# Two strips of 64 columns for the first two token groups of the expert matmuls, in place of four strips of 32

## What was changed

For the first two groups, `up` uses one stationary tile of 64 columns (both groups) in two strips of 64; a strip multiplies two quarters of the hidden columns, in four pieces of 448. `down` does the same with two strips of 512 output columns each. The third group, in experts that have one, keeps the tile of 32 in four strips and the widths as they were. ScalarE and VectorE read the sums of the first two groups with another access pattern and the same number of elements.

```diff
--- before.py
+++ after.py
@@ -539,6 +539,16 @@
             for j in range(STRIPS):
                 engine.wait_ge(strip_used[j], count)
 
+        WIDE, WIDE_COLS, THIRD_GROUP = 2 * STRIP, PART // 2, 2
+
+        def wide_sums(g):
+
+            return ps[:, 2 * g:2 * g + 2, 0:WIDE_COLS]
+
+        def wide_rows(g):
+
+            return e_h[:, g * PART:(g + 1) * PART].rearrange("p (b n) -> p b n", b=2)
+
         def group_sums(g):
             return ps[:, 2 * g:2 * g + 2, :].rearrange("p b n -> p (b n)")[:, 0:PART]
 
@@ -1359,6 +1369,15 @@
                                 pe.wait_ge((in_act, in_dve)[g], held(pe, n + 1))
                             if first_unit == M_W3 and k == 0:
                                 pe.wait_ge(silu_ready, g_base + (g + 1))
+                            if g < 2:
+                                for b in range(2):
+                                    for s in range(2):
+                                        ins = pe.matmul(ps[s * WIDE:(s + 1) * WIDE, 2 * g + b, 0:WIDE_COLS], in_x[:, k, 0:WIDE],
+                                                        ring_cols(first_unit + k, (2 * s + g) * PART + b * WIDE_COLS, WIDE_COLS),
+                                                        start=k == 0, stop=k == KD - 1, tile_position=(0, s * WIDE))
+                                        if g == many - 1 or k == KD - 1:
+                                            ins.then_inc(strip_used[2 * b + s], 1)
+                                continue
                             for b, (at, wide) in enumerate(PIECES):
                                 for j in range(STRIPS):
                                     ins = pe.matmul(ps[j * STRIP:(j + 1) * STRIP, 2 * g + b, 0:wide],
@@ -1431,51 +1450,20 @@
 
                 def down():
 
-                    def cols_of_block(block, j):
-
-                        if block == PAIR:
-                            return j // 2 * HALF_COLS, HALF_COLS
-                        return j * DOWN_COLS, DOWN_COLS
-
-                    def block_product(block, r, strip, j, u):
-
-                        g = j % 2 if block == PAIR else 2
-                        at, wide = cols_of_block(block, j)
-                        a = g * PART + r * P + strip * STRIP
-                        c0 = r * D + at - (u - M_W2) % 2 * HALF_RUN
-                        return pe.matmul(ps[j * STRIP:(j + 1) * STRIP, out_bank(n, block), 0:wide], hT[:, a:a + STRIP], ring_cols(u, c0, wide),
-                                         start=strip == 0 and r == 0, stop=strip == STRIPS - 1 and r == RUN - 1,
-                                         tile_position=(0, j * STRIP))
-
-                    if not (static and n == 0):
-                        pe.wait_ge(out_ready, held(pe, outs_before(n)))
-                    pe.wait_ge(token_ready, min(n + 2, E) if static else held(pe, n + 1))
-                    final = blocks_of(n) - 1
-                    for strip in range(STRIPS):
-                        u = M_W2 + 2 * strip
-                        landed(u)
-                        for block in range(blocks_of(n)):
-                            if strip == 0:
-                                pe.wait_ge(hT_ready, g_base + (2, 3)[block])
-                            for r in range(MID_ROW):
-                                for j in range(STRIPS):
-                                    ins = block_product(block, r, strip, j, u)
-                                    if j >= STRIPS // 2 and block == final and r == MID_ROW - 1:
-                                        ins.then_inc(strip_used[j], 1)
-                        landed(u + 1)
-                        for block in range(blocks_of(n)):
-                            for j in range(STRIPS):
-                                ins = block_product(block, MID_ROW, strip, j, u if j < STRIPS // 2 else u + 1)
-                                if j < STRIPS // 2 and block == final:
-                                    ins.then_inc(strip_used[j], 1)
-                        for block in range(blocks_of(n)):
-                            for r in range(MID_ROW + 1, RUN):
-                                if static and n == E - 1 and strip == STRIPS - 1 and r > MID_ROW + 1:
-                                    pe.wait_ge(last_landed[r - MID_ROW - 2], 16)
-                                for j in range(STRIPS):
-                                    ins = block_product(block, r, strip, j, u + 1)
-                                    if block == final and r == RUN - 1:
-                                        ins.then_inc(strip_used[j], 1)
+                    def third_row(r, strip):
+
+                        for j in range(STRIPS):
+                            u = M_W2 + 2 * strip + (r > MID_ROW - (j >= STRIPS // 2))
+                            a = THIRD_GROUP * PART + r * P + strip * STRIP
+                            c0 = r * D + j * DOWN_COLS - (u - M_W2) % 2 * HALF_RUN
+                            ins = pe.matmul(ps[j * STRIP:(j + 1) * STRIP, 6 + THIRD, 0:DOWN_COLS], hT[:, a:a + STRIP],
+                                            ring_cols(u, c0, DOWN_COLS), start=strip == 0 and r == 0,
+                                            stop=strip == STRIPS - 1 and r == RUN - 1, tile_position=(0, j * STRIP))
+                            if r in (RUN - 1, MID_ROW - (j >= STRIPS // 2)):
+                                ins.then_inc(strip_used[j], 1)
+
+                    def after_strip(strip):
+
                         if strip == 0 and static and 0 < n < E - 1:
                             scatter(n, n - 1, False)
                         if strip == STRIPS - 2 and static and n + 1 < E:
@@ -1484,6 +1472,46 @@
                             for i in range(TT):
                                 for h in range(2):
                                     rows_to_sum(n, i, h)
+
+                    def wide_row(r, strip):
+
+                        for h in range(2):
+                            u = M_W2 + 2 * strip + (r > MID_ROW - h)
+                            marked = final == PAIR and r in (RUN - 1, MID_ROW - h)
+                            a = strip % 2 * PART + r * P + strip // 2 * WIDE
+                            c0 = r * D + h * HALF_COLS - (u - M_W2) % 2 * HALF_RUN
+                            wide = HALF_COLS // 2 if marked else HALF_COLS
+                            for i, at in enumerate(range(0, HALF_COLS, wide)):
+                                ins = pe.matmul(ps[h * WIDE:(h + 1) * WIDE, out_bank(n, PAIR), at:at + wide], hT[:, a:a + WIDE],
+                                                ring_cols(u, c0 + at, wide), start=strip == 0 and r == 0 and at == 0,
+                                                stop=strip == STRIPS - 1 and r == RUN - 1 and at + wide == HALF_COLS, tile_position=(0, h * WIDE))
+                                if marked:
+                                    ins.then_inc(strip_used[2 * h + i], 1)
+
+                    if not (static and n == 0):
+                        pe.wait_ge(out_ready, held(pe, outs_before(n)))
+                    pe.wait_ge(token_ready, min(n + 2, E) if static else held(pe, n + 1))
+                    final = blocks_of(n) - 1
+                    for strip in range(STRIPS):
+                        u = M_W2 + 2 * strip
+                        landed(u)
+                        third = final == THIRD
+                        if strip == 0:
+                            pe.wait_ge(hT_ready, g_base + 2)
+                        for r in range(MID_ROW):
+                            wide_row(r, strip)
+                        if third and strip == 0:
+                            pe.wait_ge(hT_ready, g_base + 3)
+                        for r in range(MID_ROW if third else 0):
+                            third_row(r, strip)
+                        landed(u + 1)
+                        for r in range(MID_ROW, RUN):
+                            if static and n == E - 1 and strip == STRIPS - 1 and r > MID_ROW + 1:
+                                pe.wait_ge(last_landed[r - MID_ROW - 2], 16)
+                            wide_row(r, strip)
+                        for r in range(MID_ROW, RUN if third else MID_ROW):
+                            third_row(r, strip)
+                        after_strip(strip)
                     if not (static and n + 1 < E):
                         scatter(n, n, True)
 
@@ -1891,7 +1919,10 @@
 
                 def silu(g):
                     strips_past(act, u_base + (past(M_W1 + KD - 2, many) + g + 1))
-                    act.activation(e_h[:, g * PART:(g + 1) * PART], group_sums(g), ACT.Silu).then_inc(silu_ready, 1)
+                    if g < 2:
+                        act.activation(wide_rows(g), wide_sums(g), ACT.Silu).then_inc(silu_ready, 1)
+                    else:
+                        act.activation(e_h[:, g * PART:(g + 1) * PART], group_sums(g), ACT.Silu).then_inc(silu_ready, 1)
 
                 def turned(g):
```

(4 more changed lines are left out.)

## The program it belongs to

```python
def moe_swiglu(x, w_router, b_router, w1, w3, w2):
    b, s, d = x.shape                       # 1, 256, 1024
    t = x.reshape(b * s, d)
    logits = jnp.dot(t, w_router) + b_router
    top_val, top_idx = lax.top_k(logits, TOP_K)          # TOP_K = 2
    top_w = jax.nn.softmax(top_val, axis=-1)
    gates = jnp.sum(jax.nn.one_hot(top_idx, N_EXPERTS) * top_w[..., None], axis=1)
    out = jnp.zeros_like(t)
    for e in range(N_EXPERTS):                           # 8
        he = jax.nn.silu(t @ w1[e]) * (t @ w3[e])        # 1024 x 3584 each
        out = out + gates[:, e:e + 1] * (he @ w2[e])     # 3584 x 1024
    return out.reshape(b, s, d)
```

## The kernel as it stood

| | |
|---|---|
| median of 3 runs | 1203.63 us |
| profiled execution | 1204.8 us, span 1203.0 us |
| PE busy | 1169.0 us (97%), 10764 instructions |
| PEld busy | 655.2 us (54%) |
| DVE, ACT, POOL busy | 348.7, 262.6, 58.6 us |
| TensorE clock granted, mean | 0.997 |
| HBM traffic | 417.45 MB read, 349 GB/s over the span; 422 to 437 GB/s in most slices after 390 us |
| chain that ended last | PE 87%, DMA 7%, ACT 2%, DVE 2% |
| of the chain, by line | L1364 (up) 37%, L1446 (down) 18% |

### One profiled run, no edit

How to read it: one execution, slowest core, us unless ns; L and a number is a source line. 1 busy time by engine, 2 the same in 40 slices (tenths; PEclk the granted TensorE clock), 3 DMA queues, 4 the chain that set the end, 5 groups by cost and what they waited for, 6 DMA issues and landing times.

```text
span 1203.0 us, 23798 instructions
## 1 busy us (share of the span) xinstructions
PE 1169.0 (97%) x10764; PEld 655.2 (54%) x10765; DVE 348.7 (29%) x605; ACT 262.6 (22%) x396; POOL 58.6 (5%) x114
## 2 busy tenths in 40 slices
PE   8999999999999999999999999999999798999998
PEld 7888888888997444433334434344443232444332
DVE  6977876667995001001001100100100010010000
ACT  6785344335781010000000001000000000000000
POOL 5401300000001000000000000000000000000000
PEclk9999999999999999999999999999999999999999
DMA  7559665554149999999999999999999999999995
GB/s 246 186 173 319 209 202 178 200 182 141 57 178 426 426 422 392 388 431 426 429 427 423 433 427 426 429 426 429 427 430 426 429 426 429 429 423 434 422 426 210
DMA packets 66360, 419.23 MB, mean 348 GB/s; under 512 B 4626, under 2 KB 39055, under 8 KB 50384
## 3 DMA queue, kind: packets, MB, share of 16 engines
q1 hardware_dynamic: 64240, 414.21, 84.6%
q0 software_dynamic: 2016, 3.46, 0.8%
HBM read 417.45 MB, written 2.10 MB: 349 GB/s over the span
## 4 chain that ended last, share of the span: by engine, by line
PE 87%; DMA 7%; ACT 2%; DVE 2%; issue 1%; POOL 0%; SPq 0%; DVEq 0%; ACTq 0%
PE ps L1364 37%; PE ps L1446 18%; DMA w_pair<-in_moe_w_dram 7%; PE ps L1102 7%; PE ps L819 5%; PE ps L821 5%; PE ps L820 5%; PE ps L1107 3%; PE ps L1392 1%; ACT expert_h L1898 1%; PE ps L1379 1%; PE ps L1347 1%; PE ps L1402 0%; DMA residual<-in_x_dram 0%; PE ps L1385 0%
## 5 line engine op out<-in xcount | busy, mean ns | idle before, releaser
L1364 PE MATMUL ps<-w_pair,expert_in 128*32 128x512 f32 (+1 forms) x4480 | 431.2, 543 | 12.2 <-DMA w_pair<-in_moe_w_dram 10.2
L1364 PEld LDWEIGHTS ps<-w_pair,expert_in 128*32 128x32 f32 x4480 | 160.0, 110 | 274.3 <-issue 258.1
L1446 PE MATMUL ps<-w_pair,expert_h 128*32 128x512 f32 (+1 forms) x2016 | 183.6, 522 | 5.3 <-ACT expert_h L1898 5.3
L1942 DVE TENSOR_TENSOR w_lo<-w_raw,w_hi 128x2048 fp32r<-128x2048 f32 (+2 forms) x63 | 127.5, 2050 | 34.6 <-ACT w_hi L1516 34.5
L1446 PEld LDWEIGHTS ps<-w_pair,expert_h 128*32 128x32 f32 x2016 | 70.7, 110 | 113.3 <-issue 101.3
L1102 PE MATMUL ps<-act_both,w_hi 128*128 128x512 f32 x352 | 122.4, 396 | 0.0
L1516 ACT ACTIVATE w_hi<-w_raw 128x2048 fp32r<-128x2048 f32 (+2 forms) x62 | 104.4, 1718 | 2.6 <-DMA w_raw<-in_mla_w_kvb_dram 1.6
L2526 DVE TENSOR_TENSOR expert_h<-expert_h,ps 128x896 f32<-128x896 f32 x20 | 21.7, 1087 | 275.1 <-PE ps L1364 275.1
L1107 PE MATMUL ps<-act_both,w_lo 128*128 128x256 f32 x352 | 91.3, 280 | 0.0
L2487 DVE COPY slot_gate<-ps 128x2 f32<-128x2 f32 x8 | 1.3, 159 | 259.2 <-PE ps L1332 259.2
L1898 ACT ACTIVATE expert_h<-ps 128x896 f32<-128x896 f32 x20 | 17.9, 918 | 255.9 <-PE ps L1379 255.9
(11 more groups left out here) (386 smaller groups left out, 1292.1 us busy)
## 6 DMA issues: line engine op xcount, KB each, us to landing
w_pair<-in_moe_w_dram SPq DMA_DIRECT2D x59, 3584.0 KB, 35.4
w_pair<-in_moe_w_dram SPq DMA_DIRECT2D x42, 1792.0 KB, 12.6
w_raw<-in_ffn_w_dram SPq DMA_DIRECT2D x33, 1024.0 KB, 5.5
w_ring<-in_moe_w_dram SPq DMA_DIRECT2D x16, 1792.0 KB, 31.9
w_raw<-in_lru_w_in_dram SPq DMA_DIRECT2D x8, 1024.0 KB, 5.2
w_ring_low<-in_moe_w_dram SPq DMA_DIRECT2D x8, 896.0 KB, 23.5
w_ring_high<-in_moe_w_dram SPq DMA_DIRECT2D x8, 896.0 KB, 31.0
w_ring_high<-in_moe_w_dram SPq DMA_DIRECT2D x7, 1024.0 KB, 37.5
```

Source lines behind the costliest of these rows:

```text
L1364: ins = pe.matmul(ps[j * STRIP:(j + 1) * STRIP, 2 * g + b, 0:wide], in_x[:, k, g * STRIP:(g + 1) * STRIP], ring_cols(first_unit + k, j * P ...
L1446: return pe.matmul(ps[j * STRIP:(j + 1) * STRIP, out_bank(n, block), 0:wide], hT[:, a:a + STRIP], ring_cols(u, c0, wide), start=strip == 0 ...
L1942: dve.tensor_tensor(w_lo[s][:, 0:w], raw[s][:, 0:w], w_hi[h][:, 0:w].bitcast(F32), ALU.subtract).then_inc(lo_ready, 1)
```

## Timing with the edit

New time over old: 1.0091, so slower.

| | before | after |
|---|---|---|
| median | 1204.31 us (4 runs) | 1215.49 us (4 runs) |
| profiled execution, span | 1204.8 us, 1203.0 us | 1214.83 us, 1213.1 us |
| PE busy, instructions | 1169.0 us, 10764 | 1191.8 us, 7948 |
| chain: PE, DMA | 87%, 7% | 94%, 0% |

The kernel became slower by 11 us: the ratio is 1.0091, with a 95% interval from 1.0079 to 1.0102. It runs 2816 fewer matmul instructions and takes longer over them.

What follows compares the result with a forecast made beforehand. TensorE streaming and DMA at full rate were taken as close limits in the expert stage; 19 us of shape changes less about 11 absorbed leaves 8 us, so 1211 us, 8 in 10 between 1200 and 1228.

Steps and rivals of the forecast that it cites:

- The bound: Expert stage: TensorE at 4.52 or 3.04 us a unit, close to DMA's 4.29 us; a TensorE gain brings 3 us at most.
- the streaming isn't shortened: First two groups, each k: same 3 us with 16 instructions two abreast instead of 32 four abreast; the halved loads were hidden already.
- The number of changes: Experts with three groups: `up` goes to 32 columns and back in 16 units, `down` four times per strip; 48 each, 192 in all.
- The price: TensorE, each change of tile shape: about 0.15 us from the trace, perhaps 0.1 us among column strips, 19 us in all.
- The figure from the row: Two identity matmuls in the last expert: 0.19 + 0.11 us over the usual pace, read as about 0.15 us for a change.
- What is absorbed: Added TensorE work hidden in the 10 us of weight waits between 895 and 1000 us and a little more: about 11 us.
- the prediction's own second sum: Whole kernel, at 0.15 us for each change of shape: 29 - 11, or 1222 us.
- The way to the other side: Changes between column strips hidden like loads; TensorE gains the hundredth by which it misses its pace, 1201 us; faster 0.12.
- The worse case: Tile of 64: loads of 64 columns show up between two strips; no size or chance of its own given.

## Afterwards

### Why the time came out higher, and where the prediction was right or wrong

The main cause: in the four experts with three token groups TensorE goes back and forth between the stationary tile of 64 columns and the tiles of 32, 48 times in an expert and 192 times in all, and each change of shape costs it about 0.14 us. With the same instructions in another order, the third group first in every other row block, which has 48 changes fewer, the kernel took 1209.9 us instead of 1215.5; with 112 more it took 1231.6; with the tile of 64 kept only where no third group follows it took 1202.9, as fast as before, and TensorE's work for a pair of experts, read where nothing waits, was 197.8 us, beside 197.3 before and 204.0 after.

The bound was named rightly. The prediction set the time that TensorE takes for a unit of weights, 4.52 us with three groups and 3.04 with two, beside the 4.29 us in which DMA brings one, and concluded that added work on TensorE would show once it had used up the waits for weights. After, TensorE never waits for weights and DMA still moves 428 GB/s.

That the streaming isn't shortened was right. The 8 row blocks of w3 in an expert with two groups take 24.25 us with the tile of 64 and took 24.21 with four strips of 32. Half the instructions and half the weight loads were worth nothing, since the loads had been hidden behind the matmuls and two strips abreast on 64 tokens stream as many columns as four abreast on 32.

The number of changes was right to a few, and they are the cost. (Three of the 48 in an expert lead to matmuls on the whole array, to which the kernel before changes as well.) The price was the term that was mis-sized. The prediction read 0.15 us from the identity matmuls of the last expert, then allowed that a change among column strips costs less, "say 0.1 us: 19 us in all". The runs show about 0.14 us: TensorE's work grew by 26.8 us where 19 were forecast, and in kernels that differ only in the order of the instructions 12 or 28 changes more in a pair of experts cost 0.143 to 0.146 us each. The figure from the row was nearer than the discount on it, for which there was no row.

What is absorbed was mis-sized as well, and partly made up for it: the prediction took 11 us and the runs show 16.3. It counted the 10 us of waits between 895 and 1000 us and little else. Two things were left out, a gap of 2.0 us at 780 us and the lower clock behind the waits: behind 5.24 us without work the granted clock was 0.50 (940 to 942 us), and 64 instructions took 7.81 us instead of 6.22. The mean clock of 0.98 from 895 to 1000 us and from 1000 to 1105, where it was 1.00 before that, pointed at it. So 19 - 11 = 8 us was forecast and 26.8 - 16.3 = 10.5 us is the sum, beside 11 us measured. The 1211 us forecast lies 4.5 us under the 1215.5 measured, in the range. With the 0.15 us of the row and the 16.3 us that were really absorbed, 192 changes would have given 28.8 - 16.3 = 12.5 us, 1216 us; the prediction's own second sum, 29 - 11 or 1222 us, missed by what is absorbed.

The way to the other side (changes hidden like weight loads) is refuted. The first load on the new shape starts 0.70 us after the end of the one before, together with the first matmul on it, where the gap between loads on one shape is 0.23 to 0.30 us and they run during the matmul before. The worse case, loads of 64 columns that show between two strips, is refuted too by the 24.25 us beside 24.21.

The Trainium skill, TensorEngine Tiling (Array Packing), Key Properties, says that "Changing tiling mode (not just tile) drains the TensorE". The trace agrees in that matmuls on the new shape start 0.1 us later than the pace, on all strips at once; the whole price here is the 0.14 us above. Whether the whole array must be empty or only the columns under the new tile stays open: the run that gave the matmuls on the tile of 64 in an order with one strip ahead of the other moved it by 0.06 us only.

### What to carry to other kernels

Count the changes of tile shape along TensorE's instruction stream before mixing shapes, and put all work of one shape together: here the price is about 0.14 us each time, and halving the blocks (16 instructions to 8) doubled what was paid. Wider stationary tiles in fewer strips saved 2816 instructions here and no time, since the loads were hidden. Where two engines are nearly level, work out what the waits really cost, with the slower clock behind them, since that is what added work gets for nothing, as far as it lies ahead of the last wait.

### What the runs showed of the hardware that was not expected

Two strips given in a staggered order in the program still ran abreast, 0.06 us apart: the second strip's first matmul, behind two of the first strip in the program, started 0.01 us after the first of them. So matmuls of different strips aren't held in the program's order as strictly as I had assumed, and the run took 1217.1 us instead of the 1240 or more expected.

Added work and lost time trade nearly one for one ahead of the last wait, near 1000 us, which has about three of the four pairs of experts before it. With the product of w2 in four strips of 32 again and the third group first in every other row block of w1 and w3, these three add 9.0 us of work and 9.6 less are lost; with the first of the two edits alone it is 14.2 and 14.6, with the second alone 14.9 and 13.8. After the change they add 20.1 us, more than the 16.3 there were to lose. The smallest step fits less well, 1.5 us added and 3.6 less lost with the tile of 64 only in the experts with two groups; each figure is from one execution.

The lower clock doesn't follow from the length of a wait alone: after 2.31 us without work the granted clock fell and 32 instructions took 7.93 us instead of 6.2, after 2.32 us in another kernel (the second of those edits alone, at 1004 us) it stayed at 1.00 and 16 instructions took the usual 3.23 us.
